# Where VectorE splits weights and evicts accumulators beside three attentions and two layer norms

**Trace summary.** One profiled execution on the slowest core, in us unless ns is written; L12 is line 12 of the kernel. 1 busy time (PEld: TensorE's weight loads), 2 busy tenths in 40 slices (PEclk: granted clock), 3 DMA queues, 4 the chain that ended last, 5 costly groups with the idle time before them and its releaser, 6 DMA issues.

```text
span 2288.8 us, 37268 instructions
## 1 busy us (share of the span) xinstructions
PE 2240.1 (98%) x14860; PEld 1991.2 (87%) x14860; DVE 1782.9 (78%) x3492; ACT 1157.3 (51%) x2082; POOL 0.2 (0%) x4
## 2 busy tenths in 40 slices
PE   7999999999999999999999999999999999998998
PEld 7878889898899988897988987788888889978998
DVE  7788977789887898878898866477877876478877
ACT  4685554665553655458655644534222236375333
POOL 0000000000000000000000000000000000000000
PEclk9999999999999999999999999999999999999999
DMA  7316666356665565650665532024554523424653
GB/s 245 134 57 220 232 197 223 121 196 235 198 207 179 210 231 191 222 191 20 219 235 194 181 111 74 1 74 138 175 176 156 167 90 104 141 80 138 233 203 127
DMA packets 70155, 373.52 MB, mean 163 GB/s; under 512 B 7392, under 2 KB 16736, under 8 KB 37984
## 3 DMA queue, kind: packets, MB, share of 16 engines
q1 hardware_dynamic: 61472, 361.52, 46.2%
q10 hardware_dynamic: 8512, 9.63, 1.4%
HBM read 369.03 MB, written 1.05 MB: 162 GB/s over the span
## 4 chain that ended last, share of the span: by engine, by line
PE 85%; DVE 8%; ACT 3%; DMA 2%; issue 1%; ACTq 0%; DVEq 0%
PE ps L475 80%; DVE w_lo L1712 3%; DMA w_raw<-weights 2%; PE ps L800 2%; PE ps L783 1%; PE ps L738 1%; ACT hid_f L1337 1%; DVE hid_f L2091 1%; ACT w_hi L1143 1%; DVE hid_f L2106 1%; PE ps L728 1%; DVE v_sb L2205 0%; DVE a_both L1712 0%; DVE hid_both L1712 0%; DVE X L1974 0%
## 5 line engine op out<-in xcount | busy, mean ns | idle before, releaser
L475 PE MATMUL ps<-a_both,w_hi 128*128 128x256 f32 (+1 forms) x4992 | 1212.4, 329 | 20.7 <-DVE a_both L1769 10.5
L475 PEld LDWEIGHTS ps<-a_both,w_hi 128*128 128x128 f32 x4992 | 830.1, 190 | 98.4 <-issue 17.8
L475 PE MATMUL ps<-a_both,w_lo 128*128 128x256 f32 (+1 forms) x3200 | 905.2, 291 | 0.0
L1712 DVE TENSOR_TENSOR w_lo<-w_raw,w_hi 128x1024 fp32r<-128x1024 f32 (+1 forms) x632 | 707.9, 1148 | 84.9 <-ACT w_hi L1143 78.2
L475 PEld LDWEIGHTS ps<-a_both,w_lo 128*128 128x128 f32 x3200 | 608.7, 190 | 26.6
L1143 ACT CAST w_hi<-w_raw 128x1024 fp32r<-128x1024 f32 (+1 forms) x448 | 414.8, 975 | 382.4 <-DMA w_raw<-weights 381.2
L475 PE MATMUL ps<-hid_both,w_hi 128*128 128x512 f32 (+1 forms) x2088 | 577.1, 354 | 3.1 <-DVE hid_both L1712 1.6
L475 PE MATMUL ps<-hid_both,w_lo 128*128 128x256 f32 (+1 forms) x1396 | 420.4, 305 | 0.0
L475 PEld LDWEIGHTS ps<-hid_both,w_hi 128*128 128x128 f32 x2088 | 366.2, 189 | 60.4 <-DVE w_lo L1712 4.4
L475 PEld LDWEIGHTS ps<-hid_both,w_lo 128*128 128x128 f32 x1396 | 264.4, 189 | 14.3
L1149 ACT CAST w_hi<-w_raw 128x1024 fp32r<-128x1024 f32 (+2 forms) x184 | 187.7, 1020 | 0.9 <-DMA w_raw<-weights 0.9
(11 more groups left out here) (219 smaller groups left out, 1939.8 us busy)
## 6 DMA issues: line engine op xcount, KB each, us to landing
w_raw<-weights SPq DMA_DIRECT2D x250, 1024.0 KB, 4.8
pe_sb<-weights SPq DMA_DIRECT2D x96, 512.0 KB, 5.6
w_raw<-weights SPq DMA_DIRECT2D x64, 704.0 KB, 4.0
pe_sb<-na_bias ACTq DMA_DIRECT2D x32, 128.0 KB, 2.1
X<-x_t SPq DMA_DIRECT2D x2, 512.0 KB, 6.9
X<-c_rows ACTq DMA_DIRECT2D x2, 512.0 KB, 4.4
qk<-qk ACTq DMA_DIRECT2D x4, 256.0 KB, 7.1
qk<-ctx_t ACTq DMA_DIRECT2D x1, 1024.0 KB, 5.7
```

The costliest lines, as they stand in the source:

```text
L475: return nc.tensor.matmul(out, stationary, moving, start=start, stop=stop)
L1712: return v.tensor_tensor(out, a, b.bitcast(F32), ALU.subtract)
```

**Timings so far.**

| | before |
|---|---|
| median of 3 executions | 2291.14 us (2288.25 to 2291.21) |
| the profiled execution's own time | 2291.14 us |
| its span in the trace | 2288.8 us |
| TensorE matmul busy | 2240.1 us, 98% |
| VectorE busy | 1782.9 us, 78% |
| ScalarE busy | 1157.3 us, 51% |
| chain that ended last, by engine | PE 85%, DVE 8%, ACT 3%, DMA 2%, issue 1% |

**Reference program.**

```python
def first_block(x, ...):
    h = x
    for i in range(DEPTH):                      # 4: nsa, moba, conv, nsa
        a = rms_norm(h, norm_mix[i])
        ...
        h = h + m
        a = rms_norm(h, norm_ffn[i])
        h = h + swiglu(a, ffn_w_gate[i], ffn_w_up[i], ffn_w_down[i])
    return rms_norm(h, norm_final)

def second_block(x, c, ctx, c_ctx, ...):
    for i in range(DEPTH_2):                    # 2: mla, na
        ...
        x = _layer_norm(alpha * x + g1 * y, ln1_g[i], ln1_b[i])
        if need_ctx:
            ctx = _layer_norm(alpha * ctx + cg1 * yc, ln1_g[i], ln1_b[i])
        x = _layer_norm(alpha * x + g2 * _mlp(x * (1 + sc2) + sh2, mlp_w1[i], mlp_w2[i]), ln2_g[i], ln2_b[i])
        ...
    return x
```

**Modification.** The two halves of the `w_lo` split of the first whole unit behind each pair attention are issued inside the loop over the pairs (iterations 5 and 8 in NSA and NA, 3 and 5 in MoBA) and no longer behind its last items. In NSA, item 1 is normalized in iteration 2, behind the masking of item 2, as the other items are; MoBA and NA keep it in iteration 1. In `stream_layer` the second half of the split of unit `after` moves from ahead of the last centrings into the loop over the tiles, the fifth and the sixth eviction move from iterations 0 and 1 to iterations 1 and 5, and the last two evictions stand behind the loop, between the counts.

```diff
--- before.py
+++ after.py
@@ -2028,18 +2028,21 @@
                 def beside_first(k):
                     if k == -1:
                         split_half(after, 0)
+                    if k == 1:
+                        arrives(made[4])
+                    if k == 3:
                         split_half(after, 1)
-                    if k in (0, 1):
-                        arrives(made[4 + k])
-                    if k in (4, 6):
-                        arrives(made[4 + k // 2])
+                    if k == 5:
+                        arrives(made[5])
 
                 stream(0, beside_first)
                 split_half(after + 1, 0)
                 counted(8, made[4])
                 split_half(after + 1, 1)
                 counted(9, made[5])
+                arrives(made[6])
                 counted(10, made[6])
+                arrives(made[7])
                 split_half(after + 2, 0)
                 counted(11, made[7])
                 split_half(after + 2, 1)
@@ -2068,7 +2071,7 @@
                         add_square()
                     ahead(u)
 
-            def pair_attention(name, out_unit, beside=None, bias=False):
+            def pair_attention(name, beside=None, bias=False, early=False):
 
                 a, items = att[name], ITEMS[name]
                 N, W = len(items), WIDTH[name]
@@ -2107,9 +2110,9 @@
                                                               bias_ring[:, slot, :] if bias else mask, NEG_SCALE[name], 3e38,
                                                               ALU.add, ALU.min, negmax[:, i % 4, x:x + 1])
                         last.then_inc(a["s_taken"], 1)
-                    if 0 <= i - 1 < N and i != 2:
+                    if 0 <= i - 1 < N and not (early and i == 2):
                         normalize(i - 1)
-                    if i == 1:
+                    if early and i == 1:
                         normalize(1)
                     if beside:
                         beside(i)
@@ -2119,8 +2122,6 @@
                         dve.wait_ge(a["o_hi"], tiles)
                         t = items[b]["tile"]
                         minus(a_lo[:, t, LAT], ps[:, PAIR_O[t % 2], 0:S], a_hi[:, t, LAT]).then_inc(a["o_ready"], 1)
-                    if N <= i < N + 2:
-                        split_half(out_unit, i - N)
 
             def attention(name):
                 a, items = att[name], ITEMS[name]
@@ -2300,6 +2301,8 @@
                 u, _ = next_unit("DD")
 
                 def beside(i):
+                    if i in (5, 8):
+                        split_half(u + 2, (i - 5) // 3)
                     if i != 0:
                         return
                     dve.wait_ge(s["cmp_exp"], 1)
@@ -2315,7 +2318,7 @@
                     v.tensor_tensor(p_cmp.rearrange("p (n c) -> p n c", c=32)[:, :, 0:CS], rows3,
                                     cmp_sum[:, :].unsqueeze(2).to_broadcast([P, 2 * HEADS, CS]), ALU.mult).then_inc(s["cmp_p"], 1)
 
-                pair_attention(f"nsa{j}", u + 2, beside)
+                pair_attention(f"nsa{j}", beside)
                 mixer_ends(col("norm_ffn", 3 * j * KD, KD), "A")
 
             def run_moba(_):
@@ -2327,7 +2330,8 @@
                 for i in range(3):
                     values("DD", i * KV, KV)
                 u, _ = next_unit("DD")
-                pair_attention("moba0", u + 2)
+                pair_attention("moba0", lambda i: split_half(u + 2, (i - 3) // 2) if i in (3, 5) else None,
+                               early=True)
                 mixer_ends(col("norm_ffn", KD, KD), "A")
 
             def run_conv(_):
@@ -2685,8 +2689,10 @@
                 def beside(i):
                     if i < 2:
                         evict_values((2 * i, 2 * i + 1), made, 3 * KV, KV, bv[:, 3 * KV:4 * KV])
-
-                pair_attention("na0", u + 2, beside, bias=True)
+                    if i in (5, 8):
+                        split_half(u + 2, (i - 5) // 3)
+
+                pair_attention("na0", beside, bias=True, early=True)
                 layer_scales("ln1_g", "ln1_b", 1, 1, 3)
                 layer_units((1, 2), LAT, S, True, "A")
```

**Predicted.** TensorE, busy 98% of the span, was taken to set the time, so its added waits count: 2291 + 7 (norms) + 3.2 (NSA) + 1 (MoBA) + 0.3 (NA) - 0.5 (item 1) = 2302 us, range 2295 to 2308.

**After the run.** New time over old: 1.0060, so slower.

| | before | after |
|---|---|---|
| median | 2291.14 us (2288.25 to 2293.88, 5 executions) | 2303.48 us (2301.88 to 2306.23, 5 executions) |
| ratio, 95% interval | | 1.0060 (1.0049 to 1.0072) |
| span of the profiled execution | 2288.8 us | 2304.8 us |
| TensorE busy | 2240.1 us | 2243.5 us |
| VectorE busy | 1782.9 us | 1780.8 us |

The change costs 12.3 us. The loss is waiting, and a lower clock behind some of the waits.

What follows compares the result with a forecast made beforehand.

Steps and rivals of the forecast that it cites:

- 3.5 per norm: Each streamed layer norm: TensorE's second unit waits for the late A accumulator evictions, counted 3.5 us each, +7 in all.
- Two of its terms: Norm, A accumulators' release: less work ahead takes back about 0.7 us; two evictions, one count and a wait add 2.1.
- The half splits in the NSA loops: NSA loops: about 0.8 us of each of four moved halves reaches TensorE through late probabilities, +3.2 us.
- nothing came back behind the loop: End of the attention: nothing comes back, since behind the half split VectorE waits 1.54 us for ScalarE anyway.
- MoBA: MoBA attention: TensorE already waits 0.24 us for probabilities, so the moved halves cost +1 us.
- NA: NA attention: it has more slack, so the moved halves cost only +0.3 us.
- Item 1 in NSA: NSA: normalizing item 1 later frees the scores of item 2, -0.5 us.
- The strongest other side: Norms: operands start 1.1 us earlier, w_lo waits vanish, loops hide the halves: about 2288 us; faster had chance 0.07.

**Why the prediction was right, and where its terms were off.**

The forecast was 2302 us, 11 over the kernel before; it became 2303.48, 12.3 over.

**The main cause is that the last two accumulators of the layer norm are evicted too late:** that is 7.7 of 14.0 us, measured stage by stage as the time by which TensorE comes later to the same matmul. The forecast said that TensorE would wait for their banks before it can start the second of the next three units, and put their release 3.9 us behind that unit's old start. It is so: TensorE waits 2.63 us for them, where it had waited 0.77 for `w_lo`, and released, the unit starts 3.86 us later than before in each of the two norms. With the norm's part of the change alone the kernel took 2298.18 us against 2289.97; with only these two evictions put back into the loop, the first norm's loss fell from 3.86 to 1.10 us (the second's to 2.59, as the clock fell there) and the kernel took 2298.02 us. The forecast then booked 3.5 per norm, though its own sum said 3.9; the sum was right: 7.7 for both instead of 7. That it met the moment to 0.1 us is in part luck. Two of its terms were off against each other: VectorE is done with the counts ahead of these evictions only 0.4 us earlier than before, where 0.7 was forecast, and from there to the end of the last eviction it takes 1.7 us, where 2.1 was forecast.

**What it did not see in the norm.** The fifth and sixth accumulators are late as well and hold the first unit for 2.55 us. This costs little more in the changed kernel, because the second unit waits for the last eviction anyway: with these two put back early, TensorE had one wait of 5.04 us in place of the two, and the norm still cost 3.5. It also did not see the clock. In the profiled execution TensorE was at half its clock behind the second wait (in the first norm granted 0.51 for 3.41 us, 16 matmuls where the next such stretch had 30), which cost 1.47 us more in each norm. When the same kernel was run again, the clock of the second norm fell in the first unit, the wait for the second took it up, and it cost nothing; with the norm's part alone that was so in both. So in the runs of this change the term is between 0 and 2.9 us. The Trainium skill ("TensorE: Matmul & The Clock Gate", section "HAM oscillation — how this bites in real kernels") prices throttled time at one half of its length; 3.41 us at half clock would be an estimated 1.7 by that, near the 1.47 measured.

**The half splits in the NSA loops: right.** 0.8 us each was forecast, from 0.27 us of idle time in VectorE per two items against 1.22 us for a half split. With item 1 normalized early again, what is left in each NSA for two of them is 1.72 and 1.74 us, 3.5 in all against the 3.2 forecast. And nothing came back behind the loop: where VectorE had done a half split and waited 1.54 us for ScalarE, it now waits 2.66.

**MoBA: right, but too small.** 1.46 us instead of 1. TensorE waited there for probabilities already, twice 0.24 us, and of the 2.44 us of two halves 1.46 came through as longer waits. In the 32 us of this attention before the change VectorE was busy for 25.8 and ScalarE for 27.6; which of them sets the 1.46, no run shows.

**NA: right.** 0.25 us against 0.3.

**Item 1 in NSA: wrong in sign.** The forecast gave 0.5 us for masking item 2 ahead of normalizing item 1, because item 2's scores would be free sooner. But TensorE does the transposes of item 1 first: they waited 1.17 us for the later normalization, and only 0.58 of it came back where two later waits grew shorter (0.55 to 0.17 and 1.15 to 0.95). It cost 0.6 us per NSA, 1.2 in all; with the old order put back each NSA was shorter by just that. The step that failed looked at the next work of VectorE and not at what TensorE waits for next.

The parts lie apart in time, with a busy TensorE between them, and they add: 7.72 for the norms, 3.46 for the half splits in NSA, 1.16 for item 1, 1.46 for MoBA and 0.24 for NA are 14.0 us by stages, and 0 to 2.9 come on top for the clock. Measured were 12.3 us, and 13.5 us when the changed kernel was run again; the norm's part alone took 8.2 us more than the kernel before, the attentions' part alone 6.6. The gap of a microsecond or two lies within the intervals and was not traced to a stage. By stages the forecast of 11 was thus 3 us too low; that the median came closer is partly luck.

The strongest other side, that the operands start a microsecond earlier and the waits for `w_lo` vanish, came true so far: the first operand is there 1.1 us earlier in the first norm, and both waits of 0.77 us are gone. It was worth nothing, since another wait for the same start ended later. Nor did the gain show with the last two evictions back in the loop: the norm was still 1.10 us longer than before, as the fifth and the sixth held the first unit.

**What to carry to other kernels.**

An eviction is worth its 0.4 us of VectorE only on paper: its price is the moment at which the bank comes free, so look up which unit next writes that bank, and place the eviction by when that unit starts. Work that is moved from a place where an engine idles anyway into a loop costs its length less what the loop has idle, and gives back nothing where it stood if another wait ends there later: here the same half split of 1.22 us cost 0.1 us in NA, 0.7 in MoBA and 0.9 in NSA. When two waits of one engine follow each other and the second ends at a moment that another engine sets by itself, it is mainly the second that counts; what lies before it, a slower clock too, is taken up by it.

**What the runs showed of the hardware.**

After waits of TensorE of about 2.6 us its granted clock can be half of what it was (1.2 instead of 2.4 GHz). In the profiled executions of the changed kernel (two), of the norm's part alone, of the last two evictions back in the loop and of item 1 normalized early again there are together 14 waits of 2.55 to 2.66 us in the two layer norms. At nine of them a stretch at half clock began, between 0.7 us before and 0.7 us after the end of the wait; at five none did. Behind the last of the changed kernel's four waits, one of the nine, the granted clock was 1.00 for another 0.71 us (six matmuls) and then 0.50 for 3.41 us (18 matmuls).

Of two waits alike in one execution (2.57 and 2.56 us, with the last two evictions back in the loop) the first had none behind it (29 matmuls in 3.4 us) and the second had one (17 matmuls).
